# Attention: the exponential of a score tile taken in two halves of the keys, with two partial sums

### What does this kernel compute?

```python
def attend(qblk):
    sc = jnp.einsum('bqkgd,bskd->bkgqs', qblk, k).astype(jnp.float32) * scale
    p = jax.nn.softmax(sc, axis=-1).astype(v.dtype)
    return jnp.einsum('bkgqs,bskd->bqkgd', p, v)
```

### What does the change do?

The exponential of a tile is issued as two instructions of 512 keys, one for each bank, each with its own row sum; `exp_done` counts halves. TensorE waits for a half ahead of the scores that overwrite its bank and ahead of the transposes that read it. VectorE adds the two sums, waits for that addition by a semaphore, and then takes the reciprocal. The table of sums is twice as large and lies at another place in SBUF.

```diff
-        self.sm = prog.at("sm", [P, 64], kb + 92.25)
+        self.sm = prog.at("sm", [P, 2, 64], prog.S + 0.25)
...
-            if n >= 2:
-                pe.wait_ge(self.exp_done, n - 1)
-            else:
+            if n < 2:
                 self.gates(pe, 2 * n + 2)
             for half in range(2):
+                if n >= 2:
+                    pe.wait_ge(self.exp_done, 2 * n - 3 + half)
...
         def turn_p(m):
-            pe.wait_ge(self.exp_done, m + 1)
             for half in range(2):
+                pe.wait_ge(self.exp_done, 2 * m + half + 1)
...
-                nc.scalar.activation(self.PR[n % 3][:].rearrange("p (a b) -> p a b", a=2),
-                                     prog.ps[:, 2 * (n % 2):2 * (n % 2) + 2, :], ACT.Exp, bias=self.nmx[:, n:n + 1],
-                                     accum_out=self.sm[:, n:n + 1]).then_inc(self.exp_done, 1)
+                for half in range(2):
+                    nc.scalar.activation(self.PR[n % 3][:, half * 512:(half + 1) * 512],
+                                         prog.ps[:, 2 * (n % 2) + half, :], ACT.Exp, bias=self.nmx[:, n:n + 1],
+                                         accum_out=self.sm[:, half, n:n + 1]).then_inc(self.exp_done, 1)
...
-                nc.vector.reciprocal(self.inv[:, m:m + 1], self.sm[:, m:m + 1]).then_inc(self.inv_done, 1)
+                nc.vector.tensor_tensor(self.sm[:, 0, m:m + 1], self.sm[:, 0, m:m + 1], self.sm[:, 1, m:m + 1],
+                                        ALU.add).then_inc(self.summed, 1)
+                dve.wait_ge(self.summed, m + 1)
+                nc.vector.reciprocal(self.inv[:, m:m + 1], self.sm[:, 0, m:m + 1]).then_inc(self.inv_done, 1)
```

More of the change, by code:

```diff
@@ L834, in __init__ @@
         self.inv_done = prog.sem("inv_done")
+        self.summed = prog.sem("summed")
         self.o_done = prog.sem("o_done")
@@ L954, in pe @@
                     pe.wait_ge(self.inp.ga_used, TT)
-                    pe.wait_ge(self.exp_done, NT)
+                    pe.wait_ge(self.exp_done, 2 * NT)
                 for g in range(2 * (n - NT), 2 * (n - NT) + 2):
```

### What does the profiler show before the change?

One profiled execution on the slowest core, in us unless ns is written; L12 is line 12 of the kernel. 1 busy time (PEld: TensorE's weight loads), 2 busy tenths in 40 slices (PEclk: granted clock), 3 DMA queues, 4 the chain that ended last, 5 costly groups with the idle time before them and its releaser, 6 DMA issues. The chain is left out here.

```text
span 2425.4 us, 28794 instructions
## 1 busy us (share of the span) xinstructions
PE 2338.6 (96%) x11732; PEld 1943.9 (80%) x11732; DVE 1085.1 (45%) x1473; ACT 886.2 (37%) x1381; POOL 263.9 (11%) x278
## 2 busy tenths in 40 slices
PE   7999999999999899999999899989999999999998
PEld 7886788878888678888778767877788888888887
DVE  4313388845232368862632243234433344343434
ACT  4221487734322267762533122223222222222232
POOL 0095200000047500000003000000000000000000
PEclk9999999999999999999999999999999999999999
DMA  5111000033211000013411100033111111115231
GB/s 192 41 47 35 1 1 1 1 131 130 80 53 43 10 1 1 1 36 104 141 35 52 47 15 1 34 132 105 52 47 39 52 52 52 40 47 182 89 136 69
DMA packets 104051, 141.36 MB, mean 58 GB/s; under 512 B 11574, under 2 KB 64998, under 8 KB 103942
## 3 DMA queue, kind: packets, MB, share of 16 engines
q1 hardware_dynamic: 103942, 139.84, 17.4%
HBM read 123.05 MB, written 16.78 MB: 58 GB/s over the span
## 5 line engine op out<-in xcount | busy, mean ns | idle before, releaser
L190 PE MATMUL ps<-w_hi,hT_hi 128*128 128x512 f32 (+1 forms) x1760 | 681.4, 387 | 16.0 <-PEq L89 6.0
L192 PE MATMUL ps<-w_hi,hT_lo 128*128 128x512 f32 (+1 forms) x1760 | 675.2, 384 | 0.0
L191 PE MATMUL ps<-w_lo,hT_hi 128*128 128x512 f32 (+1 forms) x1760 | 675.2, 384 | 0.0
L180 DVE TENSOR_TENSOR w_lo<-w_raw,w_hi 128x2048 fp32r<-128x2048 f32 x90 | 207.7, 2308 | 573.4 <-ACT w_hi L164 570.9
L190 PEld LDWEIGHTS ps<-w_hi,hT_hi 128*128 128x128 f32 x1760 | 333.6, 190 | 83.5 <-issue 11.7
L192 PEld LDWEIGHTS ps<-w_hi,hT_lo 128*128 128x128 f32 x1760 | 333.6, 190 | 65.0
L191 PEld LDWEIGHTS ps<-w_lo,hT_hi 128*128 128x128 f32 x1760 | 333.9, 190 | 63.3 <-issue 0.5
L164 ACT ACTIVATE w_hi<-w_raw 128x2048 fp32r<-128x2048 f32 x72 | 137.8, 1913 | 532.2 <-PE ps L192 532.2
L190 PE MATMUL ps<-hT_hi,w_hi 128*128 128x512 f32 x832 | 325.4, 391 | 5.0 <-DVE X L2323 2.7
L192 PE MATMUL ps<-hT_hi,w_lo 128*128 128x512 f32 x832 | 325.1, 391 | 0.0
L191 PE MATMUL ps<-hT_lo,w_hi 128*128 128x512 f32 x832 | 325.0, 391 | 0.0
(11 more groups left out here) (188 smaller groups left out, 2419.6 us busy)
## 6 DMA issues: line engine op xcount, KB each, us to landing
w_raw<-in_w_in SPq DMA_DIRECT2D x22, 1024.0 KB, 5.2
w_raw<-in_ffn_w_up SPq DMA_DIRECT2D x44, 512.0 KB, 4.9
w_raw<-in_ffn_w_down SPq DMA_DIRECT2D x22, 1024.0 KB, 4.9
x_mid<-X SPq DMA_DIRECT2D x24, 512.0 KB, 2.9
w_raw<-in_gla_w_in SPq DMA_DIRECT2D x12, 1024.0 KB, 5.3
X<-in_x SPq DMA_DIRECT2D x16, 512.0 KB, 7.0
w_raw<-in_w_out SPq DMA_DIRECT2D x8, 1024.0 KB, 6.7
X<-x_mid SPq DMA_DIRECT2D x16, 512.0 KB, 7.1
```

The costliest lines, as they stand in the source:

```text
L180: engine.tensor_tensor(self.p.w_lo[:, slot, 0:size], self.p.w_raw[:, slot, 0:size], plane(self.p.w_hi[:, slot, 0:size]), ALU.subtract).the ...
L190: nc.tensor.matmul(out, a_hi, b_hi, start=first, stop=False)
L191: nc.tensor.matmul(out, a_hi, b_lo, start=False, stop=False)
L192: return nc.tensor.matmul(out, a_lo, b_hi, start=False, stop=last)
```

### How long did it take before?

| what | value |
| --- | --- |
| time, median of 3 runs | 2426.56 us (2423.97 to 2426.67) |
| profiled execution, its own time | 2427.1 us |
| its span in the profile | 2425.4 us |
| TensorE matmul busy | 2338.6 us, 96% |
| VectorE busy | 1085.1 us, 45% |
| ScalarE busy | 886.2 us, 37% |
| stretch 350 to 400 us (attention): TensorE, VectorE, ScalarE busy | 49.76, 43.46, 39.81 us of 50 |
| exponential, 128x1024 | 128 times, mean 1118 ns |

### What was predicted before the run?

Bound in attention's head-turning pairs: a closed chain over VectorE and ScalarE running past nearly full TensorE. About 8.5 us lost less some 2 us regained made 6.5 us slower: 2433 us, range 2424 to 2442 us.

### Faster or slower?

Slower: a run takes 0.52% more time than it did.

The kernel with the change took 2439.84 us (median of 6 runs, 2436.24 to 2442.00) against 2426.86 us before (6 runs, 2423.97 to 2428.37): a ratio of 1.0052, 95% interval 1.0039 to 1.0065, so about 13 us slower. The profiled execution took 2436.24 us by its own time, with a span of 2434.5 us.

The account below looks back on a forecast made before the run.

Parts of the forecast that it names:

- Direction: Whole kernel: slower; chance 0.55 of slower by over 0.2%, 0.32 within 0.2%, 0.13 faster by over 0.2%.
- place: Where the loss was expected: attention's pairs of steps that turn a head, 28 pairs, about 8.5 us.
- Steady state gains nothing from halves: Attention's transposes: they read an exponential two steps old, so releasing them by halves frees nobody; no gain.
- 0.3 us in each turning pair: Pairs that turn a head: 0.1 us or more of exponential plus one unhidden 0.2 us addition, 28 pairs, about 8.5 us.
- the growth of the exponential at 0.1 us: ScalarE in attention: a second read of the row sum lengthens the exponential by 0.1 us or somewhat more.
- Pairs that turn no head (plain pairs) free: VectorE in plain pairs: two additions, 0.4 us, fit into its 0.74 us idle wait for scores.
- Fill and drain give back 2 us: Start and end of each attention stage: about 0.5 us back per exposed exponential, some 2 us in all.
- strongest way to the other side: Additions and second reads vanish in slack, half-tile release halves exposed fill and drain waits: about 5 us won, 2421.5 us.

### Why was the prediction right in its direction and too small?

The forecast was 2433 us with 2424 to 2442 us as the range; measured were 2439.84 us. Direction, range and place were right; the loss was about twice the 6.5 us forecast.

**The main cause.** In attention, the pairs of steps in which the next head's query is turned (turning pairs) are decided, with the change, by a chain outside TensorE: on VectorE the row maximum of the first tile, the subtraction PT_lo, the addition, the reciprocal, the scaling by it and the maximum of the second tile; on ScalarE its exponential, the copy of the output (OT) and the upper part of the turned query (QT_hi); on VectorE its lower part (QT_lo) and the next maximum. Splitting the exponential put 0.23 us on ScalarE into this chain (1.34 us from its start to the next instruction instead of 1.11 us), and the addition ahead of the reciprocal 0.20 us on VectorE. Turning pairs grew from 6.75 to 7.08 us, which makes 7.9 of the 11.3 us that the two attention stages grew by. With the addition alone put into the old kernel they took 6.84 us, with the exponential in halves but no addition (the halves alone) 6.87 us, and with all of the change, but the odd tiles' additions and reciprocals moved behind those of the even ones, into idle time of VectorE, 6.81 us. The last of these shows that it is the order on the chain that costs: the same instructions, 7.08 or 6.81 us. The whole kernel then took 2430.07 us against 2426.22 us of the kernel before, where the change took 2439.84 us against 2426.86 us.

**Steady state gains nothing from halves: right.** The prediction said that the transposes read an exponential two steps old. With TensorE made to wait for both halves at once again, and every earlier release so given up, no pair of the steady state grew longer.

**0.3 us in each turning pair: right in the sum, wrong in the terms.** The prediction put the growth of the exponential at 0.1 us, for a second reading of the row sum, and nothing for the start of a second instruction. It grew by 0.23 us: a whole second instruction with its start and its read, 0.67 us from the start of one half to that of the other, twice, less 1.11 us. On the other hand the prediction said that ScalarE comes to QT_hi with no idle time, and took all delay as exposed. Before the change QT_hi was held by TensorE's transposes of the query: it began 0.38 us after the copy of OT did, and 0.26 us after it once the transposes ended early enough. So the chain that decided these pairs before the change ran through TensorE, and the first 0.12 us of delay on the other one cost nothing; the addition alone cost a turning pair 0.09 us and the halves alone 0.12 us, 0.21 us together where both at once cost 0.33 us. That the forecast of 0.3 us came out is luck, as the two errors cancelled: 0.20 + 0.23 - 0.12 = 0.31 us against 0.33 us measured.

The Trainium skill, in ScalarE: Activation LUTs, section What ACT_TABLE_LOAD costs, gives an activation with a per-partition bias about 280 ns and 0.833 ns for each element of a row, which makes an estimated 706 ns for 512 and 1133 ns for 1024 columns. This case's trace agrees to 3%: 687 and 1118 ns.

**Pairs that turn no head (plain pairs) free: wrong.** The prediction weighed only VectorE there, and the additions did fit into its idle time: with the addition alone these pairs stayed at 6.00 us. But it gave TensorE's finer waits no price. They cost 0.06 us in each plain pair, 34 pairs, 2 us; with TensorE's waits alone put back as before the change, these pairs fell from 6.07 us to 6.00 to 6.02 us.

**Fill and drain give back 2 us: wrong, and the step that failed most.** TensorE is indeed released earlier, by 0.43 us where about 0.5 us was forecast. In the fill of the first layer, here in the timeline of the changed kernel, the third tile's scores start 2.09 us after the first maximum (at 286.60 us), where it had been 2.52 us (289.84 - 287.32):

```profile
288.69 0.50 PE L899 MATMUL ps<-KT_st,QT_hi 128*128 128x512 f32 x1 [1.22 <-ACT PR L1004]
...
290.53 1.16 ACT L1009 ACTIVATE VS<-QKV 128x512 fp32r<-128x512 f32 x2
...
297.08 1.23 PE L912 MATMUL ps<-ident,PR 128*128 128x128 f32 x8 [1.63 <-DVE PT_lo L1084]
```

But ScalarE needs four instructions of 0.67 us for the first two exponentials, and everything behind them on ScalarE comes 0.43 us later: the copies of the values 3.93 us after the first maximum instead of 3.50 us (290.82 - 287.32). TensorE, earlier at the scores, then stands idle 1.63 us ahead of the transposes of the third tile, where the kernel before stood idle 0.90 us. The first period, up to the maximum of the fourth tile, grew from 7.95 to 8.52 us. With the halves alone it took 8.52 us as well, with the addition alone 8.15 us. At the drain nothing came back: from the start of the last maximum to the first weight load of the next stage it took 16.0 us before and 16.1 us after in the first layer, 16.1 and 16.2 us in the second. Instead of 2 us won, the fills cost 2 x (0.57 + 0.07) = 1.3 us. The prediction's strongest way to the other side, 5 us won by halving every exposed wait, was too large by its own rows as well: half of the 4.1 us that they show is 2 us.

**The account** by the two traces: 24 turning pairs x 0.33 = 7.9 us, 34 plain pairs x 0.06 = 2.0 us, the fills 1.3 us; 11.2 us, where the two stages grew by 11.3 us. The medians differ by 13.0 us. The remaining 1.7 us are open; the record shows one thing with which times go by this much and more, TensorE's granted clock. With the additions and reciprocals moved into the even steps, ten runs were spread from 2426.42 to 2435.34 us: the three up to 2426.63 us had a mean granted clock of 0.989, the four from 2433.98 us on one of 0.986. Of the changed kernel's six runs, the three up to 2439.02 us had 0.987, the three from 2440.66 us on 0.985 or 0.986. In the two profiled executions the clock stood at 0.5 (1.2 GHz) for 65.2 us before and 61.7 us after, all of it outside the two attention stages. By an estimate from these two figures, 3.5 us less at half the clock is 1.8 us; the stages outside attention, with the same instructions, took 2029.8 us before and 2027.5 us after. No run held the clock fixed.

### What carries over to other kernels?

Splitting an instruction so that its consumer may start earlier can pay only where a consumer waits for it; look first at what the wait of the consumer ends on, and then at the chain that the producer's engine is on, since there the split costs a further instruction, 0.23 us here. When a chain seems to have no idle time, ask for each of its instructions which of its inputs came last: a second chain, 0.12 us shorter or longer, decides how much of a delay is seen, and costs that share such a slack don't add. A small instruction that is not needed at once belongs behind the last link of the chain, where its engine waits anyway; here moving the addition and the reciprocal of one tile there was worth 0.27 us in each turning pair.

### What was not expected of the hardware?

A second wait ahead of an instruction of TensorE was not free here, though what it waited for, an exponential two steps old, was long done. In the step of a plain pair in which the second half of the transposes is held by PT_lo, its first weight load started 0.12 us after PT_lo had ended with two waits ahead of it, and 0.06 us after with one; the way from the first weight load of the transposes to the next product's was 0.99 us and 0.92 us. In the other step, where PT_lo had ended before the transposes began, that way was 0.99 us with either. The whole program had 29306 instructions with the finer waits and 29178 without, 128 more, one for each tile.

On VectorE, two instructions on 128x1 operands followed each other within 0.08 us where the second had no wait (reciprocal to addition, 404.43 to 404.51 us in the run with both additions in the even step), and within 0.18 us where it waited for the first (addition to reciprocal, 404.25 to 404.43 us). The Trainium skill, in VectorE: DVE Perf Modes, section The DRAIN you can't avoid, tells of eight copies that took the same time with a semaphore behind each as with one behind the last. For these short instructions the measurement differs, and it decides: the pair with a wait, which was for the result of the instruction just ahead, stood 0.10 us further apart. No run takes the wait out between the same two instructions.
